# A decoder layer on eight cores: splits on two engines, h in parts, and a residual that VectorE writes into the accumulator

### What is the reference?

```python
q_a, kv_a, k_r, qkv_d, gates = split(x @ w_in)
y_a = mla_attention(q_a, kv_a, k_r, g_q_a, w_uq, g_kv_a, w_ukv) @ w_o_mla
y_b = dilated_attention(qkv_d) @ w_o_dil        # 8 heads of 64, three patterns
g = sigmoid(gates + b_gate)
mixed = (g[:, :, 0] * y_a + g[:, :, 1] * y_b) @ w_out
h = layer_norm(ALPHA * x + mixed, ln1_g, ln1_b)
f = square(relu(h @ w_ff1)) @ w_ff2             # 4096 hidden channels
out = layer_norm(ALPHA * h + f, ln2_g, ln2_b)
```

### What does the change do?

- Splits: ScalarE rounds whole units and VectorE subtracts whole units. GpSimd only copies the own rows of x.
- First steps: VectorE builds its masks after the first two pairs of splits; TensorE makes two products of zeros at the start.
- Gates: the sigmoid table is loaded by a small activation one step earlier, the two sigmoids stand apart, and the product with the second gate is made later.
- Normalisation vectors: gains and biases of both normalisations are loaded once, and four products in four row groups spread them over the partitions, ahead of the first statistics. The products of the second sublayer's gain are gone from their old place.
- h in parts: the normalised rows are made in two halves and transposed in two parts, the first products of w_ff1 wait for single tiles, and the units of w_ff1 come in the order of the tiles. One product whose output nobody reads stands behind the first statistics.
- Residual: VectorE writes alpha times h, bias and gain included, into the accumulator bank, in place of eight products of TensorE.

```diff
-    o.2 max.7 pv.5 p_t.6 o.3 z_end.2 pv_out.5 p_copy.6 exp.7 sigmoid.0 sigmoid.1 scale.7
-    o.4 z_t.2 pv.6 p_t.7 o.5 pv_out.6 p_copy.7
-    o.6 pv.7 pv_out.7 o.7 z_end.3 z_t.3
+    o.2 max.7 pv.5 p_t.6 o.3 z_end.2 pv_out.5 p_copy.6 exp.7 to_sigmoid.0 scale.7
+    o.4 z_t.2 pv.6 o.5 p_t.7 pv_out.6 p_copy.7 sigmoid.1
+    o.6 pv.7 pv_out.7 sigmoid.0 mix_b.0 o.7 z_end.3 z_t.3
 """.split()]
 UNITS = ([("lora", k) for k in range(KD)] + [("dv", i) for i in range(KD // 2)] + [("dqk", k) for k in range(KD - 2)]
          + [("uq", k) for k in range(NQL)] + [("dqk", k) for k in range(KD - 2, KD)] + [u for u in MIDDLE if u[0] in ("z", "ukv", "o")]
...
-POOL_LOW, VECTOR_HIGH = 0.38, 96
+LN_BANK = [3, 7, 0, 1]
...
 for _b in range(NFB):
-    ORDER += _units("ff1", _b * KD, _b * KD + 4)
+    ORDER += _units("ff1", _b * KD, _b * KD + 2)
+    if not _b:
+        ORDER += [("h_rows", 1)]
+    ORDER += _units("ff1", _b * KD + 2, _b * KD + 4)
     if _b:
         ORDER += [("hidden", _b - 1)]
     ORDER += _units("ff1", _b * KD + 4, (_b + 1) * KD) + [("ff1_end", _b)]
-ORDER += [("gain", 0), ("res", 1)] + _units("ff2", 0, 4) + [("hidden", NFB - 1)] + _units("ff2", 4, KF) + [("norm", 1), ("norm_end", 1)]
+ORDER += _units("ff2", 0, 4) + [("hidden", NFB - 1)] + _units("ff2", 4, KF) + [("norm", 1), ("norm_end", 1)]
...
+_split_to(1)
+ORDER.append(("spread", 0))
 _split_to(AHEAD - 1)
...
-                return [(0, a["w_ff1"][n])]
+                return [(0, a["w_ff1"][n // KD * KD + BY_PLACE[n % KD]])]
...
...
             for n, u in enumerate(LOADS):
                 if BEFORE[n] in SN:
                     sp.wait_ge(w_low, SN[BEFORE[n]] + 1)
-                    sp.wait_ge(w_low_pool, SN[BEFORE[n]] + 1)
+                    if BEFORE[n][0] == "x":
+                        sp.wait_ge(xo_set, BEFORE[n][1] + 1)
...
                     sp.dma_start(raw_place(u)[:, first:first + src.shape[1]], src).then_inc(raw_in[SLOT[n]], 16)
-                if u == ("ff1", 3 * KD):
-                    sp.wait_ge(mix_set, 2)
-                    sp.dma_start(ln_rows, a["ln2"]).then_inc(ln_in, 16)
-                    sp.dma_start(half, a["half"]).then_inc(ln_in, 16)
+                if u == ("o", 2 * PAIRS - 1):
+                    sp.wait_ge(unit_done, UN[("dqk", KD - 1)] + 1)
+                    for g in range(4):
+                        sp.dma_start(lnt[32 * g:32 * g + 2, :], a["ln"][2 * g:2 * g + 2, :]).then_inc(ln_in, 16)
...
         def _(pool):
-            def prep(u):
-
-                src, high, lo, _, c = parts(u)
-                pool.wait_ge(w_high, SN[u] + 1)
-                if u[0] == "x":
-                    nc.gpsimd.tensor_copy(xo[:, u[1], :], src[:, 0:OWN])
-                else:
-                    pool.wait_ge(w_high_vector, RN[u] + 1)
-                nc.gpsimd.tensor_tensor(lo[:, 0:c], src[:, 0:c], high[:, 0:c].bitcast(F32), ALU.subtract).then_inc(w_low_pool, 1)
-
+            def own_rows(k):
+
+                u = ("x", k)
+                pool.wait_ge(raw_in[SLOT[LN[u]]], RAW_COUNT[u])
+                nc.gpsimd.tensor_copy(xo[:, k, :], raw_place(u)[:, 0:OWN]).then_inc(xo_set, 1)
+
+            nc.gpsimd.memset(zt[:, 0, :], 0.0).then_inc(zero_set, 1)
             nc.gpsimd.memset(eps[:, 0:1], RMS_EPS).then_inc(eps_set, 1)
             nc.gpsimd.memset(eps[:, 1:2], LN_EPS).then_inc(eps_set, 1)
...
             for kind, n in ORDER:
-                if kind == "split":
-                    prep(SPLITS[n])
+                if kind == "split" and SPLITS[n][0] == "x":
+                    own_rows(SPLITS[n][1])
...
 
             def prep(u):
 
-                src, high, _, c, _ = parts(u)
+                src, high, _ = parts(u)
                 act.wait_ge(raw_in[SLOT[LN[u]]], RAW_COUNT[u])
                 if u[0] != "x" and before(u):
                     act.wait_ge(unit_done, before(u))
-                ins = nc.scalar.activation(high[:, c:], src[:, c:], copy)
+                ins = nc.scalar.activation(high, src, copy)
...
             def sigmoid(e):
-                act.wait_ge(zt_read, e + 1)
+                act.wait_ge(zt_read, 2)
                 nc.scalar.activation(zt[:, e, :], zt[:, e, :], ACT.Sigmoid).then_inc(gate_set, 1)
...
             def norm_end(n):
                 act.wait_ge(var_set, n + 1)
-                nc.scalar.activation(std[:, n, 1:2], bank[0][:, 0:1], ACT.Sqrt, bias=std[:, n, 0:1]).then_inc(dev_set, 1)
+                nc.scalar.activation(std[:, n, 1:2], std[:, n, 0:1], ACT.Sqrt, bias=eps[:, 1:2]).then_inc(dev_set, 1)
                 if n == 0:
                     act.wait_ge(ht_ps, 1)
                     for p in range(KD // 2):
-                        ins = nc.scalar.activation(ht[:, p * OWN:(p + 1) * OWN], bank[4][:, p * OWN:(p + 1) * OWN], ACT.Identity,
-                                                   bias=cols[:, COL_B1 + p:COL_B1 + p + 1], scale=cols[:, COL_G1 + p:COL_G1 + p + 1])
-                    ins.then_inc(ht_first, 1)
+                        nc.scalar.activation(ht[:, p * OWN:(p + 1) * OWN], bank[4][:, p * OWN:(p + 1) * OWN], ACT.Identity,
+                                             bias=cols[:, COL_B1 + p:COL_B1 + p + 1],
+                                             scale=cols[:, COL_G1 + p:COL_G1 + p + 1]).then_inc(ht_first, 1)
+                    act.wait_ge(gain_ps, 1)
+                    nc.scalar.activation(lng2[:, :], bank[LN_BANK[2]][:, :], copy).then_inc(gain_set, 1)
+                    nc.scalar.activation(lnb2[:, :], bank[LN_BANK[3]][:, :], copy).then_inc(gain_set, 1)
...
+                elif kind == "to_sigmoid":
+                    nc.scalar.activation(std[:, 0, 3:4], eps[:, 1:2], ACT.Sigmoid)
...
             def prep(u):
 
-                src, high, lo, ch, cl = parts(u)
-                if u[0] != "x":
-
-                    dve.wait_ge(raw_in[SLOT[LN[u]]], RAW_COUNT[u])
-                    if before(u):
-                        dve.wait_ge(unit_done, before(u))
-                    nc.vector.tensor_copy(high[:, 0:ch], src[:, 0:ch]).then_inc(w_high_vector, 1)
+                src, high, lo = parts(u)
                 dve.wait_ge(w_high, SN[u] + 1)
                 if u[0] == "x":
                     own = xs[:, u[1], :, :]
                     nc.vector.tensor_tensor(own[:, 1, :], src[:, 0:OWN], own[:, 0, :].bitcast(F32), ALU.subtract)
-                low(lo[:, cl:], src[:, cl:], high[:, cl:], w_low)
+                low(lo, src, high, w_low)
...
+                if e == 2:
+                    return
+                if e == "mix_b":
+                    e = 2
                 dve.wait_ge(zt_ps, e + 1)
                 ps = bank[5][:, :]
                 if e < 2:
...
                     nc.vector.tensor_tensor(zt[:, e, :].rearrange("p (k n) -> p k n", k=KD), ps.rearrange("p (k n) -> p k n", k=KD),
                                             b_gate, ALU.add).then_inc(zt_read, 1)
                 elif e == 2:
+                    dve.wait_ge(gate_set, 1)
+                    nc.vector.tensor_tensor(mb[:, :], ps, zt[:, 1, :], ALU.mult).then_inc(zt_read, 1)
+                else:
                     dve.wait_ge(gate_set, 2)
...
-                nc.vector.tensor_scalar(std[:, n, 0:1], bank[0][:, 1:2], bank[0][:, 1:2], LN_EPS, ALU.mult, ALU.add).then_inc(var_set, 1)
+                nc.vector.tensor_scalar(std[:, n, 0:1], bank[5][:, 2:3], bank[5][:, 2:3], bank[5][:, 1:2], ALU.mult, ALU.add).then_inc(var_set, 1)
                 if n == 1:
                     dve.wait_ge(gain_set, 2)
                     link(nc.vector.scalar_tensor_tensor(out=buf, in0=bank[2][:, :], scalar=mean, in1=lng2[:, :], op0=ALU.subtract, op1=ALU.mult))
                 dve.wait_ge(dev_set, n + 1)
                 link(nc.vector.reciprocal(std[:, n, 2:3], std[:, n, 1:2]))
                 if n == 0:
-                    nc.vector.tensor_scalar(buf, bank[2][:, :], mean, std[:, n, 2:3], ALU.subtract, ALU.mult).then_inc(rows_set, 1)
+                    for c in range(2):
+                        cs = slice(c * S // 2, (c + 1) * S // 2)
+                        nc.vector.tensor_scalar(buf[:, cs], bank[2][:, cs], mean, std[:, n, 2:3], ALU.subtract, ALU.mult).then_inc(rows_set, 1)
+
+                    dve.wait_ge(rows_set, 2)
+                    dve.wait_ge(gain_ps, 1)
+                    nc.vector.scalar_tensor_tensor(out=rows[:, 1, :], in0=buf, scalar=ALPHA, in1=bank[LN_BANK[0]][:, :],
+                                                   op0=ALU.mult, op1=ALU.mult).then_inc(g1_read, 1)
                     dve.wait_ge(ht_ps, 2)
                     for p in range(KD // 2, KD):
-                        ins = nc.vector.tensor_scalar(ht[:, p * OWN:(p + 1) * OWN], bank[3][:, (p - 4) * OWN:(p - 3) * OWN],
-                                                      cols[:, COL_G1 + p:COL_G1 + p + 1], cols[:, COL_B1 + p:COL_B1 + p + 1], ALU.mult, ALU.add)
-                    ins.then_inc(ht_second, 1)
```

(127 more changed lines are left out.)

### What does the profiler show before the change?

How to read it: one execution, slowest core, us unless ns; L and a number is a source line. 1 busy time by engine, 2 the same in 40 slices (tenths; PEclk the granted TensorE clock), 3 DMA queues, 4 the chain that set the end, 5 groups by cost and what they waited for, 6 DMA issues and landing times.

```text
span 226.9 us, 2863 instructions; the slowest of 8 cores (223.0 to 226.9 us)
## 1 busy us (share of the span) xinstructions
PE 206.4 (91%) x1053; PEld 115.7 (51%) x1053; DVE 75.1 (33%) x160; ACT 71.3 (31%) x142; POOL 51.7 (23%) x61
## 2 busy tenths in 40 slices
PE   3299999999999999999998894799999999999981
PEld 0299988899995565333443542233333363333221
DVE  0899677646495214253231303100000020000013
ACT  3576497365441384142327500101111101000000
POOL 1499763873487303000000000000000000000000
PEclk9999999999999999999999999598888868888886
DMA  5999999999999998999999999999999999930001
GB/s 126 277 322 323 306 325 313 332 330 358 339 336 330 300 321 289 286 307 345 336 349 346 338 347 278 317 341 345 355 333 352 337 293 317 340 142 0 0 0 48
DMA packets 20216, 64.53 MB, mean 284 GB/s; under 512 B 2405, under 2 KB 2791, under 8 KB 20202
## 3 DMA queue, kind: packets, MB, share of 16 engines
q1 hardware_dynamic: 19896, 64.20, 86.6%
q10 hardware_dynamic: 306, 0.15, 0.3%
HBM read 64.08 MB, written 0.26 MB: 284 GB/s over the span
## 4 chain that ended last, share of the span: by engine, by line
PE 87%; DVE 4%; ACT 3%; DMA 2%; issue 1%; POOL 0%; ACTq 0%; DVEq 0%; POOLq 0%
PE bank L925 43%; PE bank L881 25%; PE bank L876 4%; PE bank L1060 3%; DMA columns<-in_cols 2%; PE bank L1126 2%; PE bank L1070 2%; PE bank L1084 1%; PE bank L1153 1%; DVE bn_statistics L799 1%; ACT kv_then_probabilities L557 1%; PE bank L1054 1%; ACT L557 1%; PE bank L1131 1%; PE bank L1105 1%
## 5 line engine op out<-in xcount | busy, mean ns | idle before, releaser
L421 POOL TENSOR_TENSOR weight_parts<-raw_loads,weight_parts 128x389 fp32r<-128x389 f32 (+2 forms) x25 | 32.9, 1318 | 20.6 <-DVE weight_parts L677 14.6
L881 PE MATMUL bank<-weight_parts,x_t 128*128 128x288 f32 (+1 forms) x168 | 32.1, 349 | 0.0
L881 PEld LDWEIGHTS bank<-weight_parts,x_t 128*128 128x128 f32 x168 | 28.8, 203 | 2.7
L473 ACT ACTIVATE weight_parts<-raw_loads 128x928 fp32r<-128x928 f32 (+2 forms) x25 | 21.2, 861 | 14.5 <-DMA raw_loads<-in_w_in 9.1
L667 DVE TENSOR_TENSOR weight_parts<-raw_loads,weight_parts 128x635 fp32r<-128x635 f32 (+2 forms) x25 | 18.0, 719 | 6.7 <-ACT weight_parts L473 6.7
L881 PE MATMUL bank<-x_t,weight_parts 128*128 128x384 f32 x96 | 18.1, 336 | 0.0
L925 PE MATMUL bank<-raw_loads,h_t 128*64 128x512 f32 x68 | 17.7, 677 | 0.0
L881 PEld LDWEIGHTS bank<-x_t,weight_parts 128*128 128x128 f32 x96 | 17.0, 188 | 0.7
L925 PE MATMUL bank<-raw_loads,hidden_t 128*64 128x512 f32 x60 | 16.2, 701 | 0.0
L925 PE MATMUL bank<-raw_loads,x_own 128*64 128x512 f32 x64 | 16.1, 608 | 0.0
L799 DVE BATCH_NORM_STATS2 bn_statistics<-bank 128x6 f32<-128x512 f32 x2 | 1.4, 698 | 43.2 <-PE bank L925 43.2
(11 more groups left out here) (177 smaller groups left out, 264.6 us busy)
## 6 DMA issues: line engine op xcount, KB each, us to landing
raw_loads<-in_w_ff SPq DMA_DIRECT2D x32, 512.0 KB, 18.8
late_raw_loads_of_ring<-in_w_ff SPq DMA_DIRECT2D x19, 512.0 KB, 17.8
raw_loads<-in_w_gate SPq DMA_DIRECT2D x16, 512.0 KB, 16.5
raw_loads<-in_w_in SPq DMA_DIRECT2D x8, 512.0 KB, 15.7
raw_loads<-in_w_in SPq DMA_DIRECT2D x8, 336.0 KB, 9.3
late_raw_loads_of_ring<-in_w_out SPq DMA_DIRECT2D x5, 512.0 KB, 9.1
late_raw_loads_of_values<-in_w_ff SPq DMA_DIRECT2D x5, 512.0 KB, 18.4
raw_loads<-in_x_t SPq DMA_DIRECT2D x8, 256.0 KB, 8.9
```

The lines of the kernel that those rows point to most:

```text
L421: nc.gpsimd.tensor_tensor(lo[:, 0:c], src[:, 0:c], high[:, 0:c].bitcast(F32), ALU.subtract).then_inc(w_low_pool, 1)
L473: ins = nc.scalar.activation(high[:, c:], src[:, c:], copy)
L881: ins = nc.tensor.matmul(out_, stationary(s), moving(m), start=first and n == 0, stop=last and n == 2)
```

### What were the times without the change?

| what | value |
|---|---|
| time, median of 3 runs | 229.04 us (228.62 to 229.43) |
| span of the profiled execution, slowest core | 226.9 us (cores 223.0 to 226.9) |
| TensorE busy | 206.4 us, 91% |
| VectorE, ScalarE, GpSimd busy | 75.1, 71.3, 51.7 us |
| chain that ended last | 87% TensorE, 4% VectorE, 3% ScalarE, 2% DMA |
| last bn_statistics of VectorE begins | 219.88 us |
| traffic | 64.53 MB, mean 284 GB/s |

### Faster or slower?

The edit saved 7.0% of the run time.

| | before | changed |
|---|---|---|
| first comparison, median of 4 runs | 229.24 us (228.62 to 229.50) | 213.01 us (212.57 to 213.69) |
| ratio | | 0.9297, 95% interval 0.9276 to 0.9318 |
| span of the profiled execution | 226.9 us | 211.4 us |
| mean granted TensorE clock of its cores | 0.913 to 0.929 | 0.979 to 0.993 |
| two later comparisons, on two chips, at full clock: ratio | | 1.0005 (0.9967 to 1.0042) and 0.9917 (0.9885 to 0.9948) |

What follows compares the result with a forecast made beforehand. TensorE, busy 91% of the span, and DMA engines saturated until about 204 us were taken as the bounds; 2.0 + 1.2 + 1.3 + 1.0 + 4.8 = 10.3 us would turn 229.04 into about 218.7 us, range 215.8 to 222.5 us.

Steps and rivals of the forecast that it cites:

- The clock as a constant of the kernel: Feed-forward stretch: granted clock taken as 0.8 in most slices; only part of the stretch at 0.66 to come back, about 1 us.
- the way to a slower kernel: Feed-forward stretch: clock falling from 0.8 to 0.66 throughout adds about 15 us to 72 us, near 234 us; slower, chance 0.04.
- The margin of the loads: End of the kernel: some 15 us of weights lie ready, so TensorE may gain about ten microseconds before loads limit.
- Start: First weight splits: masks put behind them and VectorE subtracting alone let the first product start near 7.8 us, saving about 2.0 us.
- Gates: Sigmoids of 1.15 us in the chain behind a table load: loaded early and spread out, they give back about 1.2 us.
- First normalisation: Rows in halves and products beginning with the first h tile cut most of 1.11 us and half of 0.83 us: 1.3 us.
- Dip: TensorE's wait at the first normalisation: spread vectors and unused product keep the clock up, regaining about 1 us at 0.66.
- Gain and residual products: Second sublayer: gain products (1.26, 1.05 us) and residual products (2.02, 0.43 us) leave TensorE for idle VectorE, saving 4.8 us.
- The likeliest case: Whole kernel: 229.04 us becomes about 218.7 us, with a chance of 0.94 of being faster.

### Why was the prediction right in its direction and wrong in its size?

**The main cause of the measured 16.2 us is the granted clock: at equal clock the change was worth 0 to 2 us.** In the profiled execution of the kernel before in the first comparison, all eight cores were granted a clock of 0.81 of full speed from between 150 and 155 us on (its other executions took as long), and no core of the changed kernel was. The kernel before took 215.7 to 218.2 us, instead of 229.24 us, in later executions with all cores at full clock, on three chips. On core 0, the way from the first to the last statistics took 82.4 us in the execution with 0.81 and 70.2 us in one without: 12.2 us, for the same kernel. What is left of the 16.2 us, about 4 us, is an estimate across executions and perhaps chips. Compared side by side at full clock, the changed kernel took 0.9917 (0.9885 to 0.9948) of the time of the kernel before on one chip and 1.0005 (0.9967 to 1.0042) on another, so it saved 0 to 2 us there.

0.81 of full speed is neither of the two usual levels, 1.2 and 2.4 GHz. With eight cores equally dense, whole executions passed at full clock, and others had two cores at a mean clock of 0.87 beside two of the same die at 0.98; where 0.81 came, it stayed to the end but for dips to half clock. The Trainium skill, "TensorE: Matmul & The Clock Gate", Part 1, tells of a peak-current limiter that takes a whole die to 13/16 (81.2%) once three of its cores run dense matmuls and holds it there while the load lasts. The traces agree on the level and that it lasts; they differ on when it comes and on the whole die.

**The clock as a constant of the kernel: wrong.** The prediction carried the feed-forward clock of 0.8 that the kernel before showed in one execution over to the changed kernel. Of a better clock it counted 1 us, for a part of a short dip, and left room down to 215.8 us; a clock changed throughout stood only as the way to a slower kernel, at 0.66. This is the step that failed: the 0.81 was gone from the changed kernel, and that was worth 12 us.

**The margin of the loads: wrong.** The prediction said that TensorE could gain ten microseconds before loads became the limit, as weights lay ready for 15 us at the end. That margin belonged to a TensorE at 0.81. At full clock the kernel before begins its last statistics at 206.7 us, while the loads thin out from 200 us on. The changed kernel, with 9 us less in TensorE's line, waits for them: 2.3 us in six waits on the slowest core of the first comparison, 4.7 us in nine waits on a core of a later one. With 2.1 MB of the loads left out the changed kernel fell from between 214.2 and 214.7 us to between 208.5 and 209.8 us, and the kernel before stayed where it was (ratio 0.9987, 0.9971 to 1.0004). Without the limit by loads the change is worth at least 6.9 us. Executions in which both kernels had cores at 0.81 from about 88 us on, and did not wait for loads, lie as far apart: 229.6 to 231.5 us against 237.0 to 238.5 us (two executions of 249 us apart).

**The terms in TensorE's line.** The slowest cores of the two kernels with less to load, both at full clock, give their size (us). In the last row the changed kernel loses 1.2 us, as its last units of weights still land late:

| stretch | before | changed | gained | forecast |
|---|---|---|---|---|
| start to statistics of the first normalisation (start and gates) | 137.78 | 135.97 | 1.8 | 3.2 |
| those statistics to first product of w_ff1 (first normalisation) | 5.63 | 4.11 | 1.5 | 1.3 |
| first w_ff1 product to first hidden transposes (dip) | 13.36 | 10.97 | 2.4 | 1.0 |
| first to fourth hidden transposes (gain, residual) | 26.23 | 22.82 | 3.4 | 4.8 |
| sum so far | | | 9.1 | 10.3 |
| fourth transposes to last statistics | 24.89 | 26.10 | -1.2 | 0 |

- Start (VectorE subtracts whole units, its masks later): forecast 2.0 us. In the profiles of the first comparison it was 1.65 us by the end of the longest run of products of the projections (44.34 against 42.69 us). The first product came 3.1 us earlier, but the next units waited for their splits and loads.
- Gates (table load and sigmoids moved): forecast 1.2 us; by the first statistics the lead had grown from 1.65 to 2.62 us, so 1.0 us, with whatever else changed on the way.
- First normalisation (rows in halves, products that begin with the first tile of h): right. 5.65 us became 4.36 us in the profiles of the first comparison, 1.3 us as forecast. The products that spread gains and biases did overlap, in 1.14 us together, where two gain products in the same rows took 2.3 us.
- Dip (TensorE kept busy during the wait, so that its clock stays up): mis-sized, 2.4 us instead of 1.0 us on a core that did not fall. Of the cores outside 0.81, two of eight fell to half clock in the changed kernel of the first comparison, all eight in the kernel before (0.81 came after it), two of six in the kernel before with two products added in the wait, five of six in the changed kernel without its unused product, and four of four with its wait left empty.
- Gain and residual products taken off TensorE: mis-sized, 3.4 us instead of 4.8 us. Their durations of 1.26, 1.05, 2.02 and 0.43 us were read in an execution at 0.81 and, inside them, down to half clock (0.71 on average from 180 to 190 us); at full clock they measure 1.05, 0.86, 1.19 and 0.22 us.

**The likeliest case by luck.** 218.7 us lies between the two answers, about 222 us (an estimate: 229.24 less the 6.9 us that the change gains in TensorE's line) had 0.81 come again, and the measured 213.01 us without it.

**What stays open.** Why 0.81 came to all eight cores of the kernel before in the first comparison, and to none of the changed kernel there, is not settled. Two explanations fell. An empty wait at the first normalisation does not bring it: cores with that wait left empty fell to half clock for 7 to 10 us and then ran on at full clock. An occupied wait does not prevent it: with two products added to the old wait, a core that never left full clock was granted 0.81 from about 147 us. Nor does the change keep 0.81 away as such: in later comparisons 10 of 14 and 6 of 9 executions of the changed kernel had cores at 0.81, in the profiled ones from about 88 us on. But the onset behind the first normalisation, at 147 to 155 us, was seen only in the kernel before, in the first comparison and with the two products added, and by the mean clocks of the cores in none of the 27 executions of the changed kernel. It was as absent from the later executions of the kernel before itself. Whether the change keeps that onset away was not shown either way; if it does, the 12 us belong to the change after all.

### What carries over to other kernels?

Look at the granted clock of every core before taking a duration from a row: a sum built on rows at 0.81 is a sum for that execution. Run the unchanged kernel again, on another chip if there is one, to see whether it also runs at the other clock, and only then speak of what a change brings. Where DMA engines are full for nine tenths of the span, reckon the room for TensorE at its full clock, and measure it by leaving a part of the loads out of both kernels.

### What did the runs show of the hardware that was not expected?

- The granted clock of 0.81 comes to pairs of neighbouring cores (0 and 1, 2 and 3, and so on), not always to a die. In the traces it set in at two places of the program, about 88 us and 147 to 155 us, each time some 4 to 9 us after TensorE had come back to dense work at full clock behind a wait, and stayed to the end but for dips to half clock. In the profiled executions, cores that had it from about 88 us spanned 228 to 229 us in the changed kernel and 235.4 and 235.5 us in the one before.
- Four products of 2 rows by 512 columns in four row groups took 1.14 us together, at full clock; two such products in the same row group took 1.91 us at full clock and 2.31 us at 0.81.
- The changed kernel at full clock took 213.0, 214.6 and 216.9 us in three comparisons (medians), the kernel before 216.2 to 217 us on the three chips where it had full clock. On core 0 the DMA share from 198 to 200 us was 0.75 in the first and 0.98 in the slowest of the three; why the loads end later there was not tried.
